# All four token sums of the paired pieces at 128 instead of 192 modulo 256 bytes

## The chip, the cores and the metric

One core of one Trainium2 chip. The metric is the device time of one execution in microseconds; less is better. Three runs of the kernel before are at hand, and one further execution was profiled.

## The reference

Two post-norm layers on 256 positions of width 2048, all in float32. Layer 0 mixes tokens by causal pooling over windows of 2, 4, 8 and 16; layer 1 by causal differential attention with 12 heads. Beside the mixer, both layers attend with 4 heads into 256 memory tokens. Cut to the part that the change is in, each layer ends with:

```
h  = x @ w_up                       # 2048 -> 2 * 5632
hc = conv_b + sum(conv_w[kk] * hp[:, kk:kk+S] for kk in range(3))
f  = (silu(hc[..., :5632]) * hc[..., 5632:]) @ w_down    # 5632 -> 2048
x  = layernorm(alpha * x + f)
```

## The kernel before, in words

**Products.** A float32 product is made of three TensorE matmuls on rounded halves (`product3`, lines 1771 to 1775): every operand is split into hi, its rounded value, and lo, what is left; hi by hi, hi by lo and lo by hi are added in PSUM. ScalarE makes the hi of a weight (line 631, or 641 in a paired piece), VectorE the lo (1063, or 1069), into rings of eight slots `w_hi` and `w_lo`. Weights come in pieces of 512 rows by 512 columns (four granules of 128 rows), one DMA each on SP's queue (line 513), into the four slots of `raw`.

In a features product (`features_granule`, line 1777) the weights are the operand that is loaded into TensorE, 128 columns at a time, and the tokens `xT` stream past, 256 columns. In a tokens product (`tokens_granule`, 1788) the tokens are loaded, 128 at a time, and 512 columns of weights stream past. A matmul record on PE and a weight load record on PEld go together; in a row of the trace "acc<-w_hi,pairs_x" says which tensors the two operands come from, in the order of their names and not of their parts.

**Down-projection.** 5632 rows by 2048 columns are taken in four chunks of 512 columns, each of eleven pieces. The pieces 1, 3, 5 and 7 of the chunks 1, 2 and 3 (`PAIRED`, `DOWN_PAIRS`, lines 115 and 116; three of them in the last chunk of layer 0) are paired: two by two blocks of tokens and weights are multiplied in seven units instead of eight (`UNITS`, line 117), each unit being two times `product3` on 128 loaded tokens and 256 streamed weight columns, so six matmuls (`paired_piece`, 1804). The order of the units is written out: 1, 2, 3, 5, 7, 6, 4. Units 1, 2 and 4 load slices of `act`; units 3, 5, 7 and 6 load sums of four blocks of tokens, `pair_x` (line 1814), which the trace calls pairs_x. The 24 matmuls of these four units follow one another in every paired piece, and twelve on `act` come before and six after. The other pieces of a chunk are plain: four granules of six matmuls with 512 streamed columns.

`pair_x` holds, for each of the four sums and four pieces, two parts (hi and lo) of two times 128 tokens. It is made once in a layer, during chunk 0: VectorE forms the sums in `conv` (`pair_step`, 1707), ScalarE writes the hi parts (1011) and VectorE the lo parts (1717). ScalarE begins this after the last up-projection granule has been used (line 1013). The weight sums of units 5, 7, 6 and 4 are formed by VectorE beside the splits (`sum_weights`, 1071).

**Places.** Tensors stand one behind another in each partition; the first one that the kernel makes begins at byte 1152. `region` (273) lays several sets of tensors over the same place, one set for each stage, all beginning where `regions` begins (byte 95616). Three margins (line 48) are unused tensors of 64, 192 and 64 bytes that move what stands behind them: `split_margin` ahead of `raw`, `w_hi` and `w_lo`; `moving_margin` ahead of the regions; and in most regions `margin`, behind `xT`, ahead of `act` and of what is loaded as tokens. Sizes between them are multiples of 256 bytes, so that modulo 256

| tensor | first byte | modulo 256 |
|---|---|---|
| w_hi, w_lo | 33984, 50368 | 192 |
| xT (streamed in the up-projection) | 95616 | 128 |
| memT (streamed in layer 0's memory keys, loaded for others) | 149120 | 128 |
| act (loaded in the down-projection) | 128448 | 192 |
| pair_x before | 95680 | 192 |

The lines that decide these:

```
SPLIT_MARGIN, MOVING_MARGIN, STATIONARY_MARGIN = 16, 48, 16
...
split_x = ("xT", [P, KT, 2, S], F32R)
...
margin = ("margin", [P, STATIONARY_MARGIN], F32)
xT, _, act = region("ffn", [split_x, margin, ("act", [P, FF_T, 2, S], F32R)])
...
_, pair_x = region("pairs", [margin, ("x", [P, len(PAIR_SUM), len(PAIRED), 2, 2, P], F32R)])
```

and in `paired_piece`, what a unit loads and streams:

```
if r in PAIR_SUM:
    x = tuple(pair_x[:, PAIR_SUM[r], PAIRED.index(k), q, part, :] for part in range(2))
else:
    kt, t = PIECE * k + 2 * q + (r in (2, 4)), int(r == 4)
    x = tuple(act[:, kt, part, t * P:(t + 1) * P] for part in range(2))
ns = slice(q * HALF, (q + 1) * HALF)
```

Of the kernel before, what the change touches and what calls it, by code (L numbers as in the profile page):

```python
# [16 lines left out]
F32R = mybir.dt.float32r  # L17
# [5 lines left out]
P = 128  # L23
# [91 lines left out]
PAIRED = (1, 3, 5, 7)  # L115
# [5 lines left out]
PAIR_SUM = {5: 0, 7: 1, 6: 2, 3: 3}  # L121
# [132 lines left out]
def build(nc, a):  # L254
    ctx = ExitStack()

    def sb(name, shape, dt=F32, stack=ctx):
        return stack.enter_context(nc.sbuf_tensor(name, shape, dt))
# [14 lines left out]
    def region(name, parts):  # L273

        stack = ExitStack()
        made = [sb(f"{name}_{n}", shape, dt, stack) for n, shape, dt in parts]
        stack.close()
        return made
# [3 lines left out]
    margin = ("margin", [P, STATIONARY_MARGIN], F32)  # L282
    xT, _, act = region("ffn", [split_x, margin, ("act", [P, FF_T, 2, S], F32R)])
    _, x_rows = region("tokens", [margin, split_x])
    _, _, kvbuf, qmT0, _, memT, _, x_raw = region("memory", [
        split_x, margin, ("kv", [P, 8, 512], F32), ("qmT", [P, MEM_HEADS, S], F32), ("moving_margin", [P, MOVING_MARGIN], F32), ("memT", [P, KT, 2, S], F32R),
        ("between", [P, KT, S], F32), ("x", [P, KT, S], F32)])
    first, = region("head", [("first", [P, KT, CHUNK + S], F32)])

    _, _, _, _, _, dT, pool_h, pool_a, pool_b, probs0, _, pool_hi2, pool_lo2 = region("pool", [  # L290
        split_x, margin, ("kv", [P, 8, 512], F32), ("qmT", [P, MEM_HEADS, S], F32), ("moving_margin", [P, MOVING_MARGIN], F32), ("dT", [P, MIX_T, 2, S], F32R),
        ("h", [P, 4, PAD + S], F32), ("a", [P, 4, PAD + S], F32), ("b", [P, 4, PAD + S], F32),
        ("probs", [P, 2, TT, S], F32), ("apart", [P, POOL_APART], F32)] + [(f"w_{x}", [P, 2, CHUNK], F32R) for x in ("hi", "lo")])
    _, _, h_tok, qkT, qmT1, kv1, probs1, scores, square, rot = region("diff", [
        split_x, margin, ("h_tok", [P, TT, DIFF_W], F32), ("qkT", [P, HEADS, 2 * S], F32), ("qmT", [P, MEM_HEADS, S], F32),
        ("kv", [P, 4, 512], F32), ("probs", [P, 2, TT, S], F32),
        ("scores", [P, TT, 2, S], F32), ("square", [P, 2 * TT, P], F32), ("rot", [P, 4, 128], F32)])
# [3 lines left out]
    _, _, _, _, up_hi2, up_lo2 = region("up_pair", [split_x, margin, ("act", [P, FF_T - 2 * PIECE - 5, 2, S], F32R), apart] + pair_split)  # L301
    _, _, _, _, _, _, _, kv_hi2, kv_lo2 = region("kv_head", [
        split_x, margin, ("kv", [P, 8, 512], F32), ("qmT", [P, MEM_HEADS, S], F32), ("moving_margin", [P, MOVING_MARGIN], F32),
        ("memT", [P, KT, 2, S], F32R), ("apart", [P, POOL_APART], F32)] + pair_split)
    head_split = [(f"w_{x}", [P, HEAD, CHUNK], F32R) for x in ("hi", "lo")]
    _, _, next_hi, next_lo, held_hi, held_lo, turned, rows = region("next", [split_x, margin] + head_split + [
        ("held_" + n, shape, dt) for n, shape, dt in held_split] + [("tokens", [P, TT, CHUNK], F32), ("rows", [P, 2, ROWS], F32)])
    _, _, _, next_raw = region("next_from", [split_x, margin, head_split[0], ("raw", [P, HEAD, CHUNK], F32)])
    _, _, out_gb = region("last", [split_x, margin, ("gb", [P, 2, D], F32)])
    _, pair_x = region("pairs", [margin, ("x", [P, len(PAIR_SUM), len(PAIRED), 2, 2, P], F32R)])  # L310
    sb("regions", [P, (KT + FF_T) * 2 * S + STATIONARY_MARGIN])

    table = sb("table", [P, DEPTH, TABLE])
# [1926 lines left out]
```

## Time and profile before

| | |
|---|---|
| runs | 2093.23, 2092.5, 2091.29 us; median 2092.5 |
| profiled execution | 2091.67 us, of which the span from the first to the last instruction is 2089.5 |
| granted TensorE clock | 1.000 of full speed |
| PE (matmuls) busy | 2083.9 us, 14522 matmuls |
| PEld (weight loads) busy | 1922.5 us |
| VectorE, ScalarE busy | 1522.7 us, 1225.1 us |
| DMA | 404.53 MB read from HBM, 195 GB/s over the span |

The profile is that of one execution. Busy time of PE counts stretches in which any matmul is under way; matmuls are pipelined, so that one starts before the one before it has ended, and a mean duration is longer than the distance between two starts. In the views by line a row gives the source line, the engine, the operation, the tensors, the shapes and the count, then busy time in us and the mean duration in ns, then the engine's idle time before these instructions. L1773, L1774 and L1775 are the three matmuls of `product3`, whatever calls it; the tensors tell the stage.

### The profile page before, as it was taken

What the parts mean: (1) busy time and instruction counts of PE and PEld (TensorE: products, weight loads), DVE (VectorE), ACT (ScalarE), POOL (GpSimd) and SP (SyncE); (2) the same over time, 40 slices, a digit from 0 to 9 for tenths busy, and PEclk for the clock granted to TensorE, in tenths of its full rate; (3) what the DMA queues carried; (4) which work ended last, traced back from release to release, by engine and by line L of the source; (5) the groups of instructions that cost most, each with busy time, mean ns of one, the idle gap of its engine ahead of it and who ended that gap; (6) DMA issues with size and microseconds to landing.
All of it is one profiled execution on the core that took longest, in us unless ns stands there. A gap on an engine that the chain in (4) does not pass through costs nothing.

```text
span 2089.5 us, 38857 instructions
## 1 busy us (share of the span) xinstructions
PE 2083.9 (100%) x14522; PEld 1922.5 (92%) x14522; DVE 1522.7 (73%) x2701; ACT 1225.1 (59%) x2220; POOL 2.7 (0%) x12
## 2 busy tenths in 40 slices
PE   9999999999999999999999999999999999999999
PEld 8999889999999998888888888899999999988887
DVE  5767777767666679888756558767766676688888
ACT  5655566556555555665656666566555565555654
POOL 0000000000000000000000000000000000000000
PEclk9999999999999999999999999999999999999999
DMA  9655666555665555556554454746665556565554
GB/s 351 235 171 167 211 218 215 186 197 181 201 200 185 197 181 202 194 189 222 193 170 156 169 180 167 255 152 192 201 197 186 200 181 201 179 203 183 201 202 161
DMA packets 201630, 408.96 MB, mean 196 GB/s; under 512 B 7616, under 2 KB 9152, under 8 KB 200768
## 3 DMA queue, kind: packets, MB, share of 16 engines
q1 hardware_dynamic: 201392, 407.45, 57.8%
q8 instruction: 59, 0.97, 0.2%
q14 instruction: 35, 0.29, 0.0%
q10 hardware_dynamic: 144, 0.26, 0.0%
HBM read 404.53 MB, written 3.15 MB: 195 GB/s over the span
## 4 chain that ended last, share of the span: by engine, by line
PE 99%; DVE 1%; DMA 0%; SPq 0%; ACT 0%; issue 0%
PE acc L1773 32%; PE acc L1775 32%; PE acc L1774 32%; PE acc L2095 0%; DMA head_first<-in_first 0%; PE acc L2069 0%; PE acc L1886 0%; PE acc L1953 0%; PE acc L1938 0%; PE acc L2119 0%; PE acc L1879 0%; PE acc L2127 0%; DVE x_tok L1744 0%; PE acc L1965 0%; SPq L532 0%; DVE x_tok L1749 0%
## 5 line engine op out<-in xcount | busy, mean ns | idle before, releaser
L1063 DVE TENSOR_TENSOR w_lo<-raw,w_hi 128x512 fp32r<-128x512 f32 x1330 | 881.4, 686 | 411.6 <-ACT w_hi L631 406.7
L631 ACT ACTIVATE w_hi<-raw 128x512 fp32r<-128x512 f32 x1330 | 811.8, 630 | 545.9 <-PE acc L1775 531.3
L1773 PE MATMUL acc<-ffn_xT,w_hi 128*128 128x256 f32 x2920 | 806.9, 276 | 0.0
L1774 PE MATMUL acc<-ffn_xT,w_hi 128*128 128x256 f32 x2920 | 806.0, 276 | 0.0
L1775 PE MATMUL acc<-ffn_xT,w_lo 128*128 128x256 f32 x2920 | 806.0, 276 | 0.0
L1774 PEld LDWEIGHTS acc<-ffn_xT,w_hi 128*128 128x128 f32 x2920 | 548.2, 188 | 0.2
L1773 PEld LDWEIGHTS acc<-ffn_xT,w_hi 128*128 128x128 f32 x2920 | 548.2, 188 | 0.2
L1775 PEld LDWEIGHTS acc<-ffn_xT,w_lo 128*128 128x128 f32 x2920 | 548.1, 188 | 0.0
L1774 PE MATMUL acc<-w_lo,ffn_act 128*128 128x512 f32 (+1 forms) x642 | 235.4, 367 | 0.0
L1773 PE MATMUL acc<-w_hi,ffn_act 128*128 128x512 f32 (+1 forms) x642 | 235.3, 366 | 0.0
L1775 PE MATMUL acc<-w_hi,ffn_act 128*128 128x512 f32 (+1 forms) x642 | 235.1, 366 | 0.0
L1773 PE MATMUL acc<-w_hi,tokens_xT 128*128 128x512 f32 x544 | 216.2, 397 | 0.0
L1775 PE MATMUL acc<-w_hi,tokens_xT 128*128 128x512 f32 x544 | 212.2, 390 | 0.0
L1774 PE MATMUL acc<-w_lo,tokens_xT 128*128 128x512 f32 x544 | 211.9, 389 | 0.0
L1340 DVE SCALAR_TENSOR_TENSOR conv<-acc,table,conv 128x255 f32<-128x255 f32 (+1 forms) x352 | 153.4, 477 | 37.4 <-ACT conv L767 25.5
L1775 PEld LDWEIGHTS acc<-w_hi,ffn_act 128*128 128x128 f32 x642 | 121.0, 188 | 19.9
L1773 PEld LDWEIGHTS acc<-w_hi,ffn_act 128*128 128x128 f32 x642 | 121.1, 189 | 19.8
L1774 PEld LDWEIGHTS acc<-w_lo,ffn_act 128*128 128x128 f32 x642 | 121.1, 189 | 19.6
L1775 PEld LDWEIGHTS acc<-w_hi,tokens_xT 128*128 128x128 f32 x544 | 102.1, 188 | 21.8
L1774 PEld LDWEIGHTS acc<-w_lo,tokens_xT 128*128 128x128 f32 x544 | 102.3, 188 | 20.3
L1773 PEld LDWEIGHTS acc<-w_hi,tokens_xT 128*128 128x128 f32 x544 | 102.2, 188 | 20.0
L641 ACT ACTIVATE w_hi<-conv 128x512 fp32r<-128x512 f32 x92 | 58.2, 633 | 57.9 <-PE acc L1775 55.4
(294 smaller groups left out, 1954.7 us busy)
## 6 DMA issues: line engine op xcount, KB each, us to landing
raw<-in_ffn_w_up SPq DMA_DIRECT2D x172, 1024.0 KB, 5.1
raw<-in_ffn_w_down SPq DMA_DIRECT2D x88, 1024.0 KB, 5.1
raw<-in_diff_w_in SPq DMA_DIRECT2D x38, 1024.0 KB, 5.3
raw<-in_w_out SPq DMA_DIRECT2D x32, 1024.0 KB, 5.1
raw<-in_pool_w_in SPq DMA_DIRECT2D x16, 1024.0 KB, 5.2
raw<-in_mem_w_kv SPq DMA_DIRECT2D x12, 1024.0 KB, 12.0
next_from_raw<-in_ffn_w_up SPq DMA_DIRECT2D x4, 1024.0 KB, 10.4
head_first<-in_first SPq DMA_DIRECT2D x5, 768.0 KB, 11.1
```

The costliest lines, as they stand in the source:

```text
L631: nc.scalar.activation(hi, raw_place(st, c, k, j), ACT.Copy).then_inc(hi_made, 1)
L641: nc.scalar.activation(by_pair(split_place(st, c, k, i)[0]), unit_source(k, r), ACT.Copy).then_inc(hi_made, 1)
L1063: nc.vector.tensor_tensor(lo, raw_place(st, c, k, j), hi.bitcast(F32), ALU.subtract).then_inc(lo_made, 1)
L1340: ins = nc.vector.scalar_tensor_tensor(to, acc[:, 2 * s + b, f * S:(f + 1) * S - lag], table[:, l, bass.ds(col, 1)], to, ALU.mult, ALU.add)
L1773: pe.matmul(out, w[0], x[0], start=start, stop=False, skip_group_check=True)
L1774: pe.matmul(out, w[0], x[1], start=False, stop=False, skip_group_check=True)
L1775: return pe.matmul(out, w[1], x[0], start=False, stop=stop, skip_group_check=True)
```

## The change

The region of the token sums loses its margin; `pair_x` then begins where the regions begin, at byte 95616, 128 modulo 256, instead of at 95680, 192 modulo 256. No instruction is added or taken away, and no other tensor moves.

```
-    _, pair_x = region("pairs", [margin, ("x", [P, len(PAIR_SUM), len(PAIRED), 2, 2, P], F32R)])
+    pair_x, = region("pairs", [("x", [P, len(PAIR_SUM), len(PAIRED), 2, 2, P], F32R)])
```

## Rows read from the trace of the kernel before

**Rows 1.** The page: TensorE's busy time and the chain that ended last.

```profile
PE 2083.9 (100%) x14522; PEld 1922.5 (92%) x14522; DVE 1522.7 (73%) x2701; ACT 1225.1 (59%) x2220; POOL 2.7 (0%) x12
...
PE 99%; DVE 1%; DMA 0%; SPq 0%; ACT 0%; issue 0%
```

**Rows 2.** Groups by line and form, PE: busy us, mean ns, idle before.

```profile
L1773 PE MATMUL acc<-ffn_xT,w_hi 128*128 128x256 f32 x2920 | 806.9, 276 | 0.0
...
L1773 PE MATMUL acc<-w_hi,ffn_act 128*128 128x512 f32 x504 | 196.4, 390 | 0.0
...
L1773 PE MATMUL acc<-w_hi,pairs_x 128*128 128x256 f32 x184 | 52.1, 283 | 0.0
...
L1774 PE MATMUL acc<-w_lo,ffn_act 128*128 128x256 f32 x138 | 39.0, 283 | 0.0
...
L1775 PE MATMUL acc<-w_hi,memory_memT 128*128 128x512 f32 x64 | 25.2, 394 | 0.0
L1774 PE MATMUL acc<-w_lo,memory_memT 128*128 128x512 f32 x64 | 25.1, 392 | 0.0
L1773 PE MATMUL acc<-w_hi,memory_memT 128*128 128x512 f32 x64 | 24.8, 388 | 0.0
```

**Rows 3.** Timeline, PE, paired pieces: start us, duration us, what.

```profile
838.38 0.28 PE L1773 MATMUL acc<-w_hi,ffn_act 128*128 128x256 f32 x1
...
839.82 0.28 PE L1773 MATMUL acc<-w_hi,pairs_x 128*128 128x256 f32 x1
...
842.70 0.28 PE L1773 MATMUL acc<-w_hi,ffn_act 128*128 128x256 f32 x1
...
850.32 0.28 PE L1773 MATMUL acc<-w_hi,pairs_x 128*128 128x256 f32 x1
```

**Rows 4.** Timeline, PE, key projection, 512 columns: first and fourth start.

```profile
28.40 0.39 PE L1773 MATMUL acc<-w_hi,memory_memT 128*128 128x512 f32 x1
...
29.09 0.39 PE L1773 MATMUL acc<-w_hi,memory_memT 128*128 128x512 f32 x1
```

**Rows 5.** Timeline, PE, up-projection: first and 22nd start.

```profile
399.77 0.28 PE L1773 MATMUL acc<-ffn_xT,w_hi 128*128 128x256 f32 x1
...
402.15 0.28 PE L1773 MATMUL acc<-ffn_xT,w_hi 128*128 128x256 f32 x1
```

**Rows 6.** Groups by line and form, PEld (weight loads).

```profile
L1773 PEld LDWEIGHTS acc<-ffn_xT,w_hi 128*128 128x128 f32 x2920 | 548.2, 188 | 0.2
...
L1773 PEld LDWEIGHTS acc<-w_hi,pairs_x 128*128 128x128 f32 x184 | 35.3, 192 | 0.0
```

**Rows 7.** Waits, 836 to 1000 us: us in total, times, longest us.

```profile
ACT w_hi L641 <- PE acc L1775: 29.4, 40, 0.8
```

**Rows 8.** Timeline, PE, pooling matmuls ahead of and behind a pause.

```profile
197.14 0.28 PE L1775 MATMUL acc<-pool_dT,w_lo 128*128 128x256 f32 x1
...
197.48 0.28 PE L1775 MATMUL acc<-pool_dT,w_lo 128*128 128x256 f32 x1
...
197.91 0.28 PE L1774 MATMUL acc<-pool_dT,w_hi 128*128 128x256 f32 x1
...
201.91 0.28 PE L1775 MATMUL acc<-pool_dT,w_lo 128*128 128x256 f32 x1
```

**Rows 9.** The tile of the token sums, its writers: duration ns min/median/max.

```profile
L1011 ACT ACTIVATE pairs_x<-conv x16: 614/616/617, 791.6 to 1891.5; 128x512 fp32r<-128x512 f32 x16
L1717 DVE TENSOR_TENSOR pairs_x<-conv,pairs_x x16: 683/684/687, 800.4 to 1894.9; 128x512 fp32r<-128x512 f32 x16
```

**Rows 10.** Timeline, PE, the plain piece behind a paired one: first and seventh start.

```profile
843.41 0.40 PE L1773 MATMUL acc<-w_hi,ffn_act 128*128 128x512 f32 x1
...
844.80 0.39 PE L1773 MATMUL acc<-w_hi,ffn_act 128*128 128x512 f32 x1
```

**Rows 11.** Windows, one round: PE, PEld, DVE, ACT, POOL busy us, PEclk, DMA share, GB/s.

```profile
849.30:859.80 10.50, 10.50 (x68) 9.54 (x68) 9.16 (x14) 6.96 (x12) 0.00 (x0) 1.00 0.62 201
```

## The prediction

> **What bounds the kernel now.** I read the page first [rows 1]: the execution took 2091.67 us, its span is 2089.5 us, TensorE's matmuls cover 2083.9 us of it, and the chain that ended last is TensorE for 99%. So the time is the sum of what the matmuls take one after another, and a few nanoseconds on a matmul of which there are hundreds is the only size that matters here.
>
> The groups of matmuls by line and form come next [rows 2]. Their duration is not what one costs, because they are pipelined; the cost is the distance from one start to the next. The timeline of a paired piece gives it [rows 3]: 24 matmuls on the token sums start at 839.82 us, the next one on other data at 842.70, so 2.88 us / 24 = 120.0 ns each. Their duration is 283 ns, so 163 ns of it overlap with what follows. In the up-projection 21 starts take 402.15 - 399.77 = 2.38 us [rows 5], 113.3 ns each, at 276 ns: again 163. In the key projection, with 512 columns, three take 29.09 - 28.40 = 0.69 us, 230 ns each [rows 4], at durations of 388, 392 and 394, mean 391: 161. So start to start is duration less some 163 ns, and [rows 2] can be read as a list of prices.
>
> What the reader is to see in that list: matmuls of one shape, 128x128 by 256 columns, stand at two prices. The 8760 of the up-projections last 276 ns, 113 each. The 552 on the token sums and the 414 others of the paired pieces last 283, 120 each. The weight loads show it too: 188 ns beside the first, 192 beside the sums [rows 6]. TensorE waits for nobody there (idle 0.0 before each of these groups, last column of [rows 2]); in the stretch with the paired pieces it is ScalarE that waits for TensorE, by up to 0.8 us at a time [rows 7].
>
> **Where the operands lie.** The kernel's first tensor begins at byte 1152 of a partition; adding up the sizes in the order of allocation gives 192 modulo 256 for the split weights, 128 for xT and the memory's memT, 192 for act and for the token sums. All steps between the slices used are multiples of 512 bytes, so each name has one place. In the up-projections the loaded operand lies at 192 and the streamed one at 128: 113 ns. In the paired pieces both lie at 192: 120 ns. So the distance of the two goes with the price. It isn't all: the pooling matmuls, 192 loaded and 128 streamed, start every 113 ns up to a pause (three from 197.14 to 197.48 us), and after it 34 starts take 201.91 - 197.91 = 4.00 us, 118 each [rows 8]. The same addresses at another phase between load and stream have another price.
>
> **The change part by part.** It moves the token sums by 64 bytes, from 192 to 128, and nothing else.
> - Removed: the margin tile of that region, which no instruction touches. It cost nothing, and there was no cover.
> - Instructions, waits, transfers: none added, none moved, on no engine and no queue. The 32 KB of the sums lay over xT's place less its first 64 bytes, plus the margin; now they lie on xT's place exactly. Their writers already wait until the last up-projection has been used, so nothing new is waited for.
> - ScalarE and VectorE write the sums, 16 instructions each of 616 and 684 ns [rows 9]. If the place changed these by the 2% that separate 192 from 188 ns in the loads, it would be 16 x 14 ns = 0.2 us on an engine that is ahead of TensorE [rows 7]: nothing on the path, 0.2 us each way without that cover.
> - The 552 matmuls on the sums: 23 paired pieces of 24 (11 in the first layer, 12 in the second). Their loaded operand is now at 128, the streamed one stays at 192. That pair of places does not occur with 256 columns in the trace, so I bound it. On the side of a gain: 113.3 ns, the lowest price of the shape, is 552 x 6.7 = 3.7 us saved. On the side of a loss: the same two places do occur with 512 columns, in the key projection (memT loaded, weights streamed), at 225, 229 and 231 ns by [rows 2], mean 228.5, against 227 for act and weights both at 192. There the new place costs about 2 ns more, not less; added to 120 that is 552 x 2 = 1.1 us lost. What I take: those three prices are the floor of their form plus 0, 4 and 6 ns, mean about 3. Put on the floor of this form, 113 + 3 = 116 ns, that saves 4 ns x 552 = 2.2 us. I take it because that row has both addresses right and only the width wrong, while the 113 of the up-projections has the distance right and its sign reversed.
> - The other 414 matmuls keep their places. Twelve of a piece come ahead of the sums, out of a 512-column stretch and so another phase, and take 839.82 - 838.38 = 1.44 us, 120 each [rows 3]: their own place decides. For the six behind the sums I take 120 too; if they took the sums' new phase over instead, 6 x 7 x 23 = 1.0 us at most. The plain piece behind opens with six starts in 844.80 - 843.41 = 1.39 us [rows 10], 232 each where 227 is usual, 0.03 us per piece, 0.7 us over 23, which may vanish or double. I leave both at nothing and put half a microsecond on the range.
> - Does a gain reach the end? A paired and a plain piece together take 850.32 - 839.82 = 10.50 us [rows 3], in which VectorE is busy for 9.16 at a DMA share of 0.62 [rows 11]. With 24 x 4 = 96 ns less, or even 24 x 6.7 = 161, VectorE still has over 1.1 us to spare per round. TensorE stays the bound and all of it arrives.
>
> Sum: 2091.67 - 2.2 = 2089.5 against the profiled execution. That one lies 0.8 us under the median of the three runs, 2092.5 (2091.29 to 2093.23), with which the result is compared, so I forecast 2092.5 - 2.2 = 2090.3 us.
>
> The trace's two prices for one shape [rows 2] go with the distance of two operands. The Trainium skill (TensorE: Matmul & The Clock Gate, Step-by-step: what each phase is for) speaks against that: it describes two independent read ports into SBUF, one for the streamed operand and one for the load, so that the address of one would not matter to the other and the sum would be 2092.5 instead of 2090.3. The rows decide for the distance as long as nothing else separates the two groups; the pooling matmuls with two prices at one pair of addresses [rows 8] leave the rule room.
>
> **The rivals.**
> - The floor: only the distance counts, in either direction, and the sums go to 113.3 ns. For it: every large group of this shape at a distance of 64 bytes has that price; the mean of 8760, pauses between them included, is 276 ns [rows 2]. Against: the 512-column row at just these places is worse than the one at equal places. 2092.5 - 3.7 = 2088.8 us.
> - Nothing moves: 120 ns is a phase into which narrow matmuls fall behind 512-column ones, and 64 bytes don't matter to it. For it: the pooling rows, the only ones with two prices. Against: the pooling price is 118, not 120, and came after a pause. 2092.5 us. By the rule of the two ports it would be this case.
> - Slower: the load of the sums, at 192 ns already longer than others, is held up further by the streamed weights at its new place, and the stream with it, as with 512 columns. It decides if those loads show more than 192 ns; the price is the 2 ns above on 552 matmuls, 2093.6 us, and were it as large as the step from 113.3 to 120, 2096.2.
>
> **How the numbers follow.** The forecast (114 to 118 ns) gets 0.38, the floor 0.30, nothing moves 0.17, slower 0.15. 0.2% is 4.2 us, about what a measurement of this kernel can tell from no change; the runs of before already spread over 1.9 us. The floor stays inside it by 0.5 us, so faster by over 0.2% needs the floor with scatter or the edges on top, a third of its 0.30: 0.10. Slower by over 0.2% needs 7.6 ns more per matmul, over the largest step between rows of the form: 0.03. The rest, 0.87, is within. The range goes from the floor less 0.6 for edges and scatter, 2088.2, to the slower case plus 0.4, 2094.0.
>
> **What would show it.** Right: matmuls on the sums at 277 to 281 ns instead of 283, their loads nearer 188, a paired and a plain piece together at about 10.40 us, all else as before. 276 ns means the floor, 283 nothing, more the slower case. The prediction would be wrong if a group outside the paired pieces moved, if TensorE began to wait for VectorE there, or if the 414 neighbours changed by more than an edge.

## The result, and the profile after

Sixteen runs of each kernel give a median of 2088.34 us (2087.47 to 2090.37) behind the change and 2092.19 us (2091.29 to 2094.32) before it: a ratio of 0.998, interval 0.9974 to 0.9986, 3.85 us less between the medians. The time fell inside the range, but the forecast's own 2.2 us does not lie within the interval (2.9 to 5.4 us); the 3.7 us of the floor rival does. The profiled execution took 2088.7 us, with a span of 2086.7 at a granted clock of 0.999 of full speed.

The page shows what [rows 1] showed, a chain that is TensorE for 99%, with less on both of TensorE's lines:

```profile
PE 2081.0 (100%) x14522; PEld 1919.3 (92%) x14522; DVE 1522.2 (73%) x2701; ACT 1225.6 (59%) x2220; POOL 2.7 (0%) x12
...
PE 99%; DVE 1%; DMA 0%; SPq 0%; ACT 0%; issue 0%
```

The groups of matmuls by line and form (busy us, mean ns of one, idle before), to be held against [rows 2]:

```profile
L1773 PE MATMUL acc<-ffn_xT,w_hi 128*128 128x256 f32 x2920 | 806.9, 276 | 0.0
...
L1773 PE MATMUL acc<-w_hi,ffn_act 128*128 128x512 f32 x504 | 196.4, 390 | 0.0
...
L1773 PE MATMUL acc<-w_hi,pairs_x 128*128 128x256 f32 x184 | 50.8, 276 | 0.0
...
L1774 PE MATMUL acc<-w_lo,ffn_act 128*128 128x256 f32 x138 | 39.0, 283 | 0.0
...
L1775 PE MATMUL acc<-w_hi,memory_memT 128*128 128x512 f32 x64 | 25.3, 396 | 0.0
L1774 PE MATMUL acc<-w_lo,memory_memT 128*128 128x512 f32 x64 | 25.3, 395 | 0.0
L1773 PE MATMUL acc<-w_hi,memory_memT 128*128 128x512 f32 x64 | 25.1, 393 | 0.0
```

The sums went from 283 to 276 ns, the price of the up-projections, and their neighbours in the same pieces stayed at 283. The weight loads of the sums went the same way, from the 192 ns of [rows 6] to 188:

```profile
L1773 PEld LDWEIGHTS acc<-w_hi,pairs_x 128*128 128x128 f32 x184 | 34.6, 188 | 0.0
```

The timeline of the first paired piece and the start of the next sums (start us, duration us, what), against [rows 3, 10]:

```profile
839.23 0.28 PE L1773 MATMUL acc<-w_hi,ffn_act 128*128 128x256 f32 x1
...
840.66 0.28 PE L1773 MATMUL acc<-w_hi,pairs_x 128*128 128x256 f32 x1
...
843.38 0.28 PE L1773 MATMUL acc<-w_hi,ffn_act 128*128 128x256 f32 x1
...
844.10 0.40 PE L1773 MATMUL acc<-w_hi,ffn_act 128*128 128x512 f32 x1
...
845.49 0.39 PE L1773 MATMUL acc<-w_hi,ffn_act 128*128 128x512 f32 x1
...
851.00 0.28 PE L1773 MATMUL acc<-w_hi,pairs_x 128*128 128x256 f32 x1
```

The 24 sums take 843.38 - 840.66 = 2.72 us, 113.3 ns each, where they took 120.0. The twelve ahead of them still take 1.43 us, the six behind 0.72 (120 each), and the six slow starts of the plain piece 1.39. From sums to sums it is 851.00 - 840.66 = 10.34 us instead of 10.50. All 23 pieces are alike: from the first of the 42 matmuls of a piece to the start behind the last it took 5.03 us before and takes 4.87 now. That is 552 x 6.67 ns = 3.68 us of the 3.85.

VectorE did not become the bound: the window of one round, columns as in [rows 11], has it busy for 9.15 of 10.34 us.

```profile
849.57:859.91 10.34, 10.34 (x68) 9.38 (x67) 9.15 (x15) 6.96 (x11) 0.00 (x0) 1.00 0.60 201
```

The spans of the two profiled executions differ by only 2.8 us. The rest is in code that the change does not touch: the first paired piece began at 838.38 us before and begins at 839.23 now, 0.85 us later. Part of it are the 192 matmuls that load memT and stream 512 columns of weights, at 393, 395 and 396 ns above against 388, 392 and 394 in [rows 2]. (The rows and the prediction call them the key projection. The code loads memT for the odd chunks of the memory weights, lines 2010 to 2013, so they are the value projection, and that is their name from here on.) They come in two stretches of 96. From the first start to the start behind the last, the first stretch took 49.69 - 27.72 = 21.97 us before and takes 50.70 - 28.30 = 22.40 now, 0.43 us more; the second takes 21.97 in both. The addresses and the instructions are the same in both kernels. The section on the hardware comes back to this.

### The profile page after: what moved, and what is told of

It reads as the page before. It is cut to its first block, busy times and chain, and to the rows that moved or that the text cites. A ratio compares the mean times of both kernels' runs of the same rounds, so it can differ in the third digit from the quotient of the medians.

```text
span 2086.7 us, 38857 instructions
## 1 busy us (share of the span) xinstructions
PE 2081.0 (100%) x14522; PEld 1919.3 (92%) x14522; DVE 1522.2 (73%) x2701; ACT 1225.6 (59%) x2220; POOL 2.7 (0%) x12
## 4 chain that ended last, share of the span: by engine, by line
PE 99%; DVE 1%; DMA 0%; SPq 0%; ACT 0%; issue 0%
PE acc L1773 32%; PE acc L1774 32%; PE acc L1775 32%; PE acc L2095 0%; DMA head_first<-in_first 0%; PE acc L2069 0%; PE acc L1886 0%; PE acc L1953 0%; PE acc L1938 0%; PE acc L2119 0%; PE acc L1879 0%; PE acc L2127 0%; DVE x_tok L1744 0%; PE acc L1965 0%; SPq L532 0%; DVE x_tok L1749 0%
## 5 line engine op out<-in xcount | busy, mean ns | idle before, releaser
L1773 PE MATMUL acc<-ffn_xT,w_hi 128*128 128x256 f32 x2920 | 806.9, 276 | 0.0
```

The source lines that it names most:

```text
L1773: pe.matmul(out, w[0], x[0], start=start, stop=False, skip_group_check=True)
```

## The experiments

Four theories were set against each other. **Distance**: the price of a 256-column matmul follows from how far the loaded operand lies from the streamed one, modulo 256. **Place**: it follows from where the loaded operand lies, whatever the streamed one does. **Direction**: it matters which of the two lies ahead. **Phase**: a price holds itself up once it has set in, and what ran just ahead decides which sets in. In what follows a distance is the place of the loaded operand less that of the streamed one: 0 in the kernel before, -64 behind the change, +64 in the up-projections. The measured price is the distance from start to start in the timeline; "a piece" is the time of its 42 matmuls, 5.03 us before and 4.87 behind the change. All kernels but the one with the sums last were run once, beside single runs of the kernel before between 2091.29 and 2094.69 us (the kernel with act and the sums both at +64 beside a median of 15 runs); so the times are given, but the verdicts rest on prices and pieces.

### The sums at +64, at 128 and at -32 bytes

```diff
-    sb("moving_margin", [P, MOVING_MARGIN])
...
+    _, pair_x = region("pairs", [("before", [P, 16], F32), ("x", [P, len(PAIR_SUM), len(PAIRED), 2, 2, P], F32R)])
+    sb("moving_margin", [P, MOVING_MARGIN])
...
-    _, pair_x = region("pairs", [margin, ("x", [P, len(PAIR_SUM), len(PAIRED), 2, 2, P], F32R)])
```

The region begins ahead of the moving margin, and its first part is 16 words for the sums at place 0 (+64), 32 words for place 64 (distance 128) and 56 words for place 160 (-32).

> The token sums lie at 0 modulo 256, 64 bytes above the streamed weights (192) instead of 64 below. Theory (distance: the price of a 256-column matmul follows from the distance of loaded and streamed operand, 64 bytes either way is the good one): the 552 matmuls on the sums last 276 ns (113.3 from start to start), loads 188 ns, time about 2088. Rival (direction: the load has to lie below the stream, as in the kernel after): over 276 ns, 283 if it is as before, time about 2092.

> The token sums at 64 modulo 256, 128 bytes from the streamed weights. Theory (distance) with a period of 128 bytes: 128 counts as 0, so 283 ns and 120 ns from start to start, time about 2092. Theory with a period of 256 bytes: not settled by it. Rival (equality: only the very same place modulo 256 is bad, any other is good): 276 ns, time about 2088.

> The token sums at 160 modulo 256, 32 bytes below the streamed weights. Theory (distance): the good place is 64 and not a smaller step, so above 276 ns, about 283 as the up-projection granules whose loaded weights lie 96 bytes off have it; time about 2092. Rival (equality): 276 ns, time about 2088.

The times were 2090.26, 2091.61 and 2090.32 us beside 2092.68 of the kernel before. One group of the sums each, at +64, 128 and -32 in turn (a mean hides a cycle, so the single starts are told behind them):

```profile
L1776 PE MATMUL acc<-w_hi,pairs_x 128*128 128x256 f32 x184 | 51.8, 281 | 0.0
```

```profile
L1776 PE MATMUL acc<-w_hi,pairs_x 128*128 128x256 f32 x184 | 51.8, 281 | 0.0
```

```profile
L1776 PE MATMUL acc<-w_hi,pairs_x 128*128 128x256 f32 x184 | 51.6, 280 | 0.0
```

At +64 every sum takes 117.9 ns (piece 4.98 us), although the up-projections, at the same distance in the same run, keep 276 to 277 ns, some 113 from start to start. So distance alone does not set the price. At the other two there is no steady price: single starts run through a cycle, 115 to 122 behind the first few with a mean of 118.3 at 128 bytes (4.99 us), 113 to 120 with a mean of 117.0 at -32 (4.95 us). Neither mean is the 276 or the 283 ns that the theories and their rivals had expected. All four places tried for the sums other than that of the weights beat 120; only -64 had reached the floor.

### The weights moved instead of the sums

```diff
-SPLIT_MARGIN, MOVING_MARGIN, STATIONARY_MARGIN = 16, 48, 16
+SPLIT_MARGIN, MOVING_MARGIN, STATIONARY_MARGIN = 32, 48, 16
-    sb("moving_margin", [P, MOVING_MARGIN])
+    sb("moving_margin", [P, MOVING_MARGIN - 16])
```

In the kernel before, the split weights go to place 0. `raw` and the buffers between the weights and the regions move by the same 64 bytes; the regions, and with them xT, act and the sums, stay. Sums and act, still at 192, are then at -64, and the up-projections at a distance of 128.

> The kernel before with the sums left at 192 and the weights w_hi and w_lo moved to 0 modulo 256 instead. Theory (distance): the sums last 276 ns although they did not move, and so do the 414 matmuls on act, which also lies at 192; the 512-column matmuls on act rise from 390 to about 391 to 392 as those of the key projection; the up-projections, now at a distance of 128, show by 276 or 283 whether 128 counts as 0 (8760 x 6.7 = 59 us slower if so). Rival (place: 192 is a bad place for the loaded sums, whatever is streamed): the sums stay at 283 ns.

It took 2142.73 us, 50.05 more than the kernel before, and the groups say where most of it went:

```profile
L1773 PE MATMUL acc<-ffn_xT,w_hi 128*128 128x256 f32 x2920 | 823.1, 282 | 0.0
...
L1774 PE MATMUL acc<-w_lo,pairs_x 128*128 128x256 f32 x184 | 51.2, 278 | 0.0
...
L1774 PE MATMUL acc<-w_lo,ffn_act 128*128 128x256 f32 x138 | 38.4, 278 | 0.0
```

The up-projections paid 823.1 - 806.9 = 16.2 us for each of their three groups [rows 2], 48.6 in all. They run through the cycle that the sums showed at 128 bytes. The sums fell from 283 to 278 ns at an unchanged place, so place falls. But 278 is a mean of two prices, as the timeline shows, first a piece of the first layer, then one of the second:

```profile
868.11 0.28 PE L1773 MATMUL acc<-w_hi,ffn_act 128*128 128x256 f32 x1
...
869.53 0.28 PE L1773 MATMUL acc<-w_hi,pairs_x 128*128 128x256 f32 x1
...
872.35 0.28 PE L1773 MATMUL acc<-w_hi,ffn_act 128*128 128x256 f32 x1
...
1963.54 0.28 PE L1773 MATMUL acc<-w_hi,ffn_act 128*128 128x256 f32 x1
...
1964.90 0.28 PE L1773 MATMUL acc<-w_hi,pairs_x 128*128 128x256 f32 x1
...
1967.62 0.28 PE L1773 MATMUL acc<-w_hi,ffn_act 128*128 128x256 f32 x1
```

Up to the sums it takes 1.42 us for twelve in the first, 1.36 in the second; the 24 sums take 2.82 and 2.72. Each piece holds one price from its first matmul to its last, 117.8 ns in all 11 pieces of the first layer and 113.3 in all 12 of the second, at the same addresses in one run. Neither distance nor direction can say that; phase can.

### The same addresses, entered differently

```diff
-UNITS = (1, 2, 3, 5, 7, 6, 4)
+UNITS = (3, 5, 7, 6, 1, 2, 4)
```

With this order a piece opens with the sums, straight out of the 512-column stretch, and its 18 act matmuls follow. It was run with the sums at -64 (the changed kernel), at +64 (with the first edit above) and at 0 (the kernel before).

> The kernel after with the units in the order 3, 5, 7, 6, 1, 2, 4: the sums (at 128, 64 below the streamed weights) come straight behind a plain piece instead of behind twelve matmuls on act. Theory (phase: at 64 bytes either way there are two prices that hold themselves up, 113.3 and 117.7 ns, and what stands before decides which): one of the two, 276 or 281 ns, possibly not the 276 of the kernel after. Rival (direction: 64 below gives 113.3, 64 above 117.7, whatever stands before): 276 ns.

> The same order with the sums at 0, 64 above the streamed weights. Theory (phase): 276 or 281 ns, possibly not the 281 of the run with the sums at 0 in the old order. Rival (direction): 281 ns.

> The kernel before, sums at 192 as the streamed weights, with the units in the order 3, 5, 7, 6, 1, 2, 4. Theory (the distance says which prices can hold themselves up, what stands before picks one of them): at distance 0 only 120 ns has been seen to hold, so 283 ns in this order too, time as before within 0.2 us. Rival (order alone: straight behind a plain piece the sums take 117.7 ns at any place): 281 ns, about 1.2 us less.

They took 2091.07 and 2090.98 us beside 2091.29, and 2091.78 beside 2094.69. One group each, at -64 and then at 0:

```profile
L1775 PE MATMUL acc<-w_hi,pairs_x 128*128 128x256 f32 x184 | 51.5, 280 | 0.0
```

```profile
L1775 PE MATMUL acc<-w_hi,pairs_x 128*128 128x256 f32 x184 | 52.1, 283 | 0.0
```

At -64 the sums take 117.7 ns in all 23 pieces: the changed kernel's addresses at another price, because other work ran ahead. At +64 it is 117.8. At 0 the first two starts are 113 and 119 ns, and everything behind is back at 120; there only that price holds.

One unit of act ahead is enough to bring the floor back:

```diff
-UNITS = (1, 2, 3, 5, 7, 6, 4)
+UNITS = (1, 3, 5, 7, 6, 2, 4)
```

> The kernel after with the units in the order 1, 3, 5, 7, 6, 2, 4: six matmuls on act ahead of the sums instead of twelve. Theory: unit 1 is at 120 ns from its second or third matmul on, so the sums are entered as in the kernel after and hold 113.3 ns, 276, time as after. Rival (the sums need the longer run-in or the loads of unit 2): 117.7 ns, time as with the sums first, about 2.4 us more than after.

```profile
L1773 PE MATMUL acc<-w_hi,pairs_x 128*128 128x256 f32 x184 | 50.8, 276 | 0.0
```

The six act matmuls ahead take 113, 119, 120, 120, 120 and 121 ns, and all 24 sums then 113.3 (piece 4.87 us; 2087.56 us beside 2094.69).

### A disturbance just ahead of the sums

```diff
+                if r == 3 and c < 3:
+                    pe.transpose(acc[:, 7, 0:P], ident[:, :], ident[:, :])
```

In two of the three chunks that have paired pieces, one transpose goes ahead of the sums, added work that is not in the reference; the third chunk has none. It was run with the sums at -64 and at +64.

> The kernel after with one more TensorE instruction, an identity transposed into an unused PSUM bank, ahead of unit 3 in the chunks 1 and 2; chunk 3 is left as it was. Theory (phase): in the chunks 1 and 2 the sums may hold 117.7 ns, in chunk 3 they hold 113.3: two prices in one run at the same addresses. Rival (direction): 113.3 in all three but for the first few.

> The same extra instruction with the sums at 0. Theory (phase): in the chunks 1 and 2 the sums may hold 113.3 ns, in chunk 3 they hold 117.7. Rival (direction): 117.7 in all three.

The first, in the timeline, a piece with the transpose and one without:

```profile
851.48 0.27 PE L1813 MATMUL acc<-ident 128*128 128x128 f32 x1
851.50 0.36 PE L1773 MATMUL acc<-w_hi,pairs_x 128*128 128x256 f32 x1
851.71 0.28 PE L1774 MATMUL acc<-w_lo,pairs_x 128*128 128x256 f32 x1
...
854.29 0.28 PE L1775 MATMUL acc<-w_hi,pairs_x 128*128 128x256 f32 x1
...
958.05 0.28 PE L1774 MATMUL acc<-w_lo,pairs_x 128*128 128x256 f32 x1
...
960.55 0.28 PE L1775 MATMUL acc<-w_hi,pairs_x 128*128 128x256 f32 x1
```

From the second sum to the last, 22 starts take 2.58 us behind a transpose, 117.3 each, and 2.50 without, 113.6. A single short instruction, with the longer first sum behind it, moves the sums to the other price, and they keep it for the whole piece, in all 16 pieces that have it and in none of the 7 that haven't. At +64 it is 117.7 to 118 with and without. The times, 2092.27 and 2094.99 us beside 2091.29, hold the transposes and the 200 ns of the first sum behind each.

### Half of the sums

```diff
-    pair_x, = region("pairs", [("x", [P, len(PAIR_SUM), len(PAIRED), 2, 2, P], F32R)])
+    pair_half = ("x", [P, 2, len(PAIRED), 2, 2, P], F32R)
+    pair_x, = region("pairs", [pair_half])
+    _, _, pair_x2 = region("pairs_b", [("first", [P, 2, len(PAIRED), 2, 2, P], F32R), margin, pair_half])
...
```

The sums of units 5 and 7 lie at 128, those of 6 and 3 at 192, so that a piece changes between the two.

> Only the sums of the units 5 and 7 at 128, those of 3 and 6 at 192, old order. Theory: 120 ns in the twelve of 3 and 6, 113.3 in the twelve of 5 and 7, as what stands before them is again a stretch at 120: 12 x 6.7 = 80 ns per paired piece and 1.8 us in all against the kernel before, half of the change. If the entry were spoilt by the short run in unit 3: 117.7 in 5 and 7, 0.6 us in all.

```profile
L1778 PE MATMUL acc<-w_lo,pairs_b_x 128*128 128x256 f32 x92 | 26.0, 283 | 0.0
...
L1779 PE MATMUL acc<-w_hi,pairs_x 128*128 128x256 f32 x92 | 25.4, 276 | 0.0
```

Each half has its own price, and half of the gain is 276 x 6.67 ns = 1.84 us (2089.97 us beside 2094.69). So the gain adds up sum by sum; it is not an event at the edge of a piece.

### The neighbours moved too

```diff
+    act_margin = ("margin", [P, 2 * STATIONARY_MARGIN], F32)
-    xT, _, act = region("ffn", [split_x, margin, ("act", [P, FF_T, 2, S], F32R)])
+    xT, _, act = region("ffn", [split_x, act_margin, ("act", [P, FF_T, 2, S], F32R)])
...
```

In the changed kernel act goes to place 0, +64 from the weights, so that the other 18 matmuls of a piece leave distance 0. (A second split pair behind act keeps its place by a margin of its own; the tensors behind the regions move by 64 bytes too.) It was run with the sums at -64, and with sums and act both at +64.

> The kernel after with act moved from 192 to 0, 64 bytes above the streamed weights. Theory: the 414 matmuls on act in the paired pieces leave 120 ns for 117.7 or 113.3, 1.0 to 2.8 us less; the 1512 on act with 512 columns lose their place at distance 0 and rise from 226.7 to about 229 as at 64 below, 3.5 us more; and the sums, entered from another phase, may hold 117.7 instead of 113.3, 2.4 us more. In all slower than the kernel after by 0.7 to 5 us. Rival (64 above is no worse than 0 for 512 columns): 390 ns there, faster than the kernel after by up to 2.8 us.

> Act and the sums both at 0, 64 bytes above the streamed weights. Theory (phase): the sums, which held 117.7 ns at 0 in three runs, are now entered from act at the same distance, and hold what act holds: 113.3 where act is at 113.3, and all 42 matmuls of a piece stand at one price. Rival (at 64 above the sums can only hold 117.7): 281 ns in the sums and 276 or 281 on act.

The groups, the sums at -64 first, then both at +64:

```profile
L1776 PE MATMUL acc<-w_hi,ffn_act 128*128 128x512 f32 x504 | 199.3, 396 | 0.0
...
L1774 PE MATMUL acc<-w_hi,pairs_x 128*128 128x256 f32 x184 | 50.8, 276 | 0.0
...
L1774 PE MATMUL acc<-w_hi,ffn_act 128*128 128x256 f32 x138 | 38.2, 277 | 0.0
```

```profile
L1775 PE MATMUL acc<-w_hi,pairs_x 128*128 128x256 f32 x184 | 51.7, 281 | 0.0
...
L1775 PE MATMUL acc<-w_hi,ffn_act 128*128 128x256 f32 x138 | 38.8, 281 | 0.0
```

With the sums at -64, 21 of 23 pieces run at 113.3 but for their first start (4.77 us); in the other two, the first of each layer, the sums take over the 117.7 at which the act matmuls ahead of them run, and the six act matmuls behind the sums are back at 113.3. So a price is handed from act to the sums, but not always from the sums to act. With both at +64 the whole piece, act and sums, has 117.75 in all 23; this fits a price that is handed on, and as well the rival that sums at +64 can only hold 117.7.

What stood just ahead of a piece can be read more closely here. The 512-column matmuls on act at +64 alternate between 231 and 236 ns. These are the last of them and the first act matmul behind it, in the first and the second piece of the kernel with the sums at -64:

```profile
841.19 0.39 PE L1776 MATMUL acc<-w_hi,ffn_act 128*128 128x512 f32 x1
841.42 0.28 PE L1774 MATMUL acc<-w_hi,ffn_act 128*128 128x256 f32 x1
...
851.70 0.40 PE L1776 MATMUL acc<-w_hi,ffn_act 128*128 128x512 f32 x1
851.94 0.28 PE L1774 MATMUL acc<-w_hi,ffn_act 128*128 128x256 f32 x1
```

Behind a last one of 230 or 231 ns the act matmuls take 117.7, in those two pieces and in all 23 with both at +64; behind one of 236 they take 113.3, in the 21 others. The run with the weights moved agrees: there the wide matmuls take 226, 229 and 232 in turn, and a piece behind 229 or 230 is at 117.8 (all 11), one behind 231 or 232 at 113.3 (all 12). So the price goes with the point of the wide cycle at which a piece is entered. No run set that point by itself, so that it decides is not shown.

Both kernels lose (2096.53 us beside 2094.69, 2099.81 beside 2091.53), because the 512-column matmuls on act got dearer: from 390, 390, 389 to 396, 395, 395 ns, so 1512 x 5.7 ns = 8.6 us by their durations, where 3.5 us had been expected from the wide rows at -64. At -64 for the sums, act's move is worth 21 x 0.107 - 2 x 0.049 = 2.1 us to the narrow matmuls and costs the wide ones four times that.

### The slow starts behind a paired piece

```diff
-UNITS = (1, 2, 3, 5, 7, 6, 4)
+UNITS = (1, 2, 4, 3, 5, 7, 6)
```

With the sums last, the plain piece is entered from matmuls at 113.3 ns instead of 120. This order might beat the change, so it was run eleven times.

> The kernel after with the units in the order 1, 2, 4, 3, 5, 7, 6: eighteen matmuls on act, then the sums, then the plain piece. Theory (the phase is handed on from one stretch to the next): the sums are entered from 120 ns and hold 113.3; the plain piece is entered from 113.3 instead of from 120, so its six slow first starts (28 ns in all) change, to nothing at best: up to 0.6 us less than the kernel after, which is 3.85 us under the kernel before. Rival (the slow starts belong to the step from 256 to 512 columns): time as the kernel after.

```profile
844.02 0.40 PE L1773 MATMUL acc<-w_hi,ffn_act 128*128 128x512 f32 x1
...
845.41 0.39 PE L1773 MATMUL acc<-w_hi,ffn_act 128*128 128x512 f32 x1
```

The sums keep 113.3 and a piece 4.87 us, and the plain piece opens with 233, 235, 229, 232 and 231 ns, its first six starts in 1.39 us as before. The median is 2088.53 us (11 runs, 2087.51 to 2091.09) against 2091.53 (15 runs), ratio 0.9986, interval 0.9977 to 0.9996. There is nothing to be had here: with the wide matmuls at distance 0, the slow starts are the same behind 113.3 as behind 120. It is not so at every place. With the weights moved the wide matmuls lie at -64, and there a plain piece behind one at 117.8 opens with 233, 236, 229 and 232 ns, behind one at 113.3 with 226, 229, 231 and 226. No kernel of the study clearly beats the changed one.

## Why the prediction missed

- **The bound, and that the whole gain arrives**: held. TensorE is the chain, and a round got shorter by 0.16 us, which is what 24 sums saved; VectorE still has 1.2 us to spare in it.
- **The sums move with the distance of the two operands**: they did, but the reason given held only in part. The weights moved in place of the sums lowered the sums' price too. But distance does not settle it: the same -64 gave 113.3 or 117.7 by what ran ahead. The pooling rows with two prices at one pair of addresses [rows 8] had said so, and I used them for a rival alone. I also passed over a small group of the kernel before, 48 up-projection matmuls whose weights lie in a second split pair at 224 modulo 256, +96 from xT. They stood at 283 ns, 120 from start to start, so that distance 0 was not alone at that price:

```profile
L1773 PE MATMUL acc<-ffn_xT,up_pair_w_hi 128*128 128x256 f32 x16 | 4.5, 283 | 0.0
```

- **The price of the sums**: this step failed. I put it at 116 ns, from the 512-column value projection ("key projection" there) at the same two places, and the term of 552 x 4 ns = 2.2 us measured 552 x 6.67 = 3.68. That row had the addresses right, but the form decides: act at 64 bytes from the weights made the 512-column matmuls 5 to 6 ns dearer and the 256-column ones cheaper in the same run, and with the weights moved, at -64, wide starts took 226, 229 and 232 ns in turn against 227 while narrow ones took 117.8 or 113.3 against 120. A wide row prices wide matmuls. The nearest row was that of the 8760 matmuls of the right width, whose reversed sign I held against it. The sign was no harmless difference either: with the sums at +64 they took 117.8, and that they came to 113.3 at -64 hangs on the act matmuls ahead.
- **The neighbours at 120**: held, in every kernel in which act lay at 192 and the weights too, but for a few at the edges. In these pieces, their distance of 0 is the one at which a single price was ever seen to hold.
- **The edge of the plain piece at nothing**: held, and the kernel with the sums last has the same slow starts behind sums at 113.3.
- **Writers and transfers at nothing**: held. The medians of the writers are 616 and 684 ns in both profiles, and the sums account for 3.68 of 3.85 us.
- **The rivals**: the floor came true in its number, 2088.8 us against 2088.34, but by luck: its reason, that only the distance counts and in either direction, did not hold, as the sums took 117.9 at +64 and 117.7 at -64 in another order. Nothing moves and the slower case are refuted: the loads of the sums came down to 188 ns, not up. The Trainium skill (TensorE: Matmul & The Clock Gate, Step-by-step: what each phase is for) has the streamed operand and the load read through two independent ports. The traces do not agree that the place of one is then indifferent to the other: moving the loaded one alone took the sums from 120 to 113.3 ns and, in the run with the weights moved, the up-projections from 276 to 282 ns of duration; moving the streamed one alone, in that run, took the sums from 120 to 117.8 or 113.3. The measurement decides.
- **The bound of 0.2%**: too coarse. I took it from three runs that spread over 1.9 us; sixteen runs gave the ratio to 0.06%, so that 0.18% could be told from nothing, and 0.87 on "within" said little.

## What to carry to other kernels

When matmuls of one shape stand at two prices, look at where both operands lie modulo 256 bytes, and take the price of a new pair of places from rows of the same width; a wider form can answer to the same move with the other sign. No place tried was dearer than equal places of loaded and streamed operand for the narrow matmuls here, and none was cheaper for the wide ones, so move only the slices that narrow matmuls read. Such a price also depends on what runs just ahead: measure the piece in its place, and measure it again when the order changes.

## What the runs showed of the hardware

The price of a 256-column matmul in these pieces is a state, not a constant. At 64 bytes either way a run of them sits at 113.3 or at 117.7 ns and stays there for a whole piece; one added transpose, or six act matmuls more or less ahead, moves the sums at -64 from one to the other. At distance 0 only 120 was held. The 48 up-projection matmuls at +96 held 120 in the kernel before and ran through a cycle of 115 to 120 in the run with the weights moved, which left their addresses alone. At 128 and at -32 bytes single starts ran through a cycle and averaged 118.3 and 117.0. That distance and history act together was shown by the runs; why a given entry leads to a given price was not, and no trace here shows the mechanism.

Unchanged code can change its state between two executions. The timeline of the changed kernel has the value projection, first and eighth start, at

```profile
28.30 0.40 PE L1773 MATMUL acc<-w_hi,memory_memT 128*128 128x512 f32 x1
...
29.94 0.40 PE L1774 MATMUL acc<-w_lo,memory_memT 128*128 128x512 f32 x1
```

1.64 us for seven, 234 ns each, where [rows 4] gave 230. The 256-column matmuls ahead of it, at +64, were at 118 ns there behind a pause of TensorE near 14 us, at 113 behind that pause in the execution before; the pooling matmuls went the other way, from means of 281, 278 and 278 ns to 279, 276 and 276. Tenths of a microsecond of difference between two profiles of this kernel are therefore no sign of a change.

Open are two things. The sums at +64 were seen at 117.7 to 118 alone, in four kernels, while the up-projections hold 113.3 at that distance and act held it in 21 pieces; whether some entry would bring the sums there was not found. And a layout in which only the act slices of the paired pieces move, with the wide ones left at 192, was not tried; by the pieces above it would, as an estimate, be worth up to 23 x 0.107 = 2.5 us more.
